# Turning an expert's gathered rows on VectorE instead of TensorE, in one inference step of a hybrid layer

## The chip, the cores and the metric

The kernel runs on 1 core of one Trainium2 chip. The metric is the device time of one execution in microseconds. A profiled execution gives the trace; its span runs from its first to its last instruction. TensorE does matrix products, VectorE, ScalarE and GpSimd do the rest, SyncE issues most loads. GpSimd issues indirect DMAs, whose rows are picked by a table of indices in SBUF.

## What is computed

One decoder layer over 1024 prompt tokens and 8 sample tokens of width 1024, in fp32: norm, a combined projection into attention and short convolution, an output projection, a residual add, and then a mixture of experts, a residual add and a final norm. The change touches the mixture of experts alone:

```python
lg = x @ w_rg + b_rg                      # 4 groups of experts: the best one
le = (x @ w_re + b_re)                    # 8 experts in that group: the best two
gates = softmax(top_v) * p_group[g_sel]
# each of 1032 tokens goes to 2 of 32 experts
hid = silu(xb @ w_gate[e]) * (xb @ w_up[e])   # 1024 -> 512
y = hid @ w_down[e]                           # 512 -> 1024
out = segment_sum(gate_s[:, None] * y, tok_s)
```

Each expert has 2 MB in each of w_gate, w_up and w_down; all 32 have 201 MB, which are read once.

## The kernel before

**Stages.** Projections and attention come first, then, tile of tokens by tile of tokens, the output projection, the norm and the router, and then 32 blocks, one an expert. A block has slots for 96 tokens, 64 in its head and 32 in its tail. A heavy block computes both, a light one its head alone (13 of 32 blocks; blocks 4 to 7 and the last four are light). The experts of the first four blocks are fixed (`FIRST = 4`); those of the others are sorted by load on VectorE while the first blocks run.

**Rows.** After the norm the rows of all tokens are stored in DRAM (`h2_rows`). `fetch` (L2561, issued at L2563 on GpSimd) gathers a block's rows into `x_rows`, 128 partitions of 4 KB at most, with an index per partition; an index out of bounds fetches nothing. The products want the rows turned, with the 1024 features on partitions. `turn_rows` (L1283) does it on TensorE by eight 128x128 transposes into PSUM (L1286), and ScalarE copies them to `xT` (`copy_rows`, L1657). Feature 128k + p stands in partition p of xT's k-th slice; `by_partition` lays the weights out on the host in the same way, 16 KB contiguous for each partition of an expert's matrix.

Block 0 is made ready in another way, to start sooner: rows of the tokens that were routed early are gathered and multiplied by the identity (`first_rows_fetched`, L1249); the rows of the last two tiles of tokens, still in SBUF, are added by products with 0/1 matrices (`first_rows_chosen`, L1257).

**Tables.** A 0/1 product on TensorE places each token's number into its expert's slot. From this VectorE makes index tables, `gidx` for the fixed blocks. `sort_experts` ranks the others, `table_by_rank` (L2225 to L2231) puts a table into order of rank: `gmid` (rows to gather) in block 1, `smid` in block 2, `smid_t` in block 3. `destinations` works out where the results go. The semaphore `sorted_in` counts finished tables.

**Order of work on each engine in block b.** TensorE: `gate_up(b)` (head L1302 and L1304, tail L1316), then block b-1's down projection (tail L1343, head L1360) with the turn of block b+1's rows and of block b's hidden rows (L1327 or L1333) between, then `gate_up(b+1)`. ScalarE: silu, copies. VectorE: `hidden_head` and `hidden_tail` (L2409, L2414), copies of results (L2426, L2430) and of the turned hidden rows (L2421); in early blocks the tables. GpSimd: when the rows of block b have been turned (`xT_ready`), it gathers those of block b+1 into the same buffer, and then sends block b-2's results to DRAM (L2573, L2568).

**Weights.** SyncE loads gate, up and down of each expert (`load_weights`, L787, two halves of 1 MB each) into a ring of nine buffers of 2 MB. The first eight matrices are loaded as SBUF comes free. The ninth (gate of block 3) waits until the rows of block 0 have been turned and until the gates are worked out (`gates_ready`, L804, set at L2342 on VectorE). VectorE does this after the count of each expert's tokens, which TensorE makes behind block 0's gate and up (`count_all`, L1233). Each later load waits for the matrix in its buffer to be used: for the end of a gate and up (L812, L814) or of a down projection (L810).

**End.** When block 30's gate and up are done, SyncE loads the rows of y of each token's first choice (L821), VectorE adds them (L2488), the second choices follow, and the final norm ends the kernel.

Of the kernel before, what the change touches and what calls it, by code (L numbers as in the profile page):

```python
# [9 lines left out]
I32 = mybir.dt.int32  # L10
# [4 lines left out]
P = 128  # L15
# [88 lines left out]
def by_partition(w):  # L104

    e, d, n = w.shape
    return w.reshape(e, d // P, P, n).transpose(0, 2, 1, 3).reshape(e * P, d // P * n)

def program(nc, a):  # L110
    with ExitStack() as ctx:
# [189 lines left out]
        gmid = pack("gidx_mid", [MID], I32)  # L301
# [12 lines left out]
        r_turn = at("r_turn", R_IS, [2, P])  # L314
        d_table, d_with_last, d_late = (scratch[:, 2 * NE * i:2 * NE * (i + 1)] for i in range(1, 4))
# [4 lines left out]
        xT = pack("xT", [KD, SLOTS])  # L320
        y_head = pack("y_halves", [D // 2])
        y_tail = pack("y_quarters", [QUART])
        r_tab = pack("r_tab", [3, NE])
        hT = [pack("hT1", [DE // P, P])]
        pack = Pack(SROW, SROW + 12 * DA)
# [19 lines left out]
        h2_d = nc.dram_tensor("h2_rows", [NTOK, D], F32, kind="Internal").ap()  # L345
        q_d = nc.dram_tensor("q_rows", [NS, DA], F32, kind="Internal").ap()
# [30 lines left out]
        sval_copied = sem("sval_copied")  # L377
        svalT_ready = sem("svalT_ready")
# [4 lines left out]
        sT_ready = sem("sT_ready")  # L383
        softmax_step = sem("softmax_step")
        sexp_ready = sem("sexp_ready")
        spT_ready = sem("spT_ready")
        spT_copied = sem("spT_copied")
# [76 lines left out]
        placed_in = sem("placed_in")  # L464
        placed_turned = sem("placed_turned")
# [189 lines left out]

        places_turned = bank(7)[:, 512 - 2 * NE:512].rearrange("p (x e) -> p x e", x=2)
# [38 lines left out]
        def _(sp):  # L695
# [29 lines left out]
            for t in range(3, len(tiles)):  # L725
# [4 lines left out]
                if t == MASK_AT:  # L730
                    sp.wait_ge(scored, NS + 1)
                    sp.wait_ge(sT_ready, 1)
                    sp.dma_start(amask, a["amask"]).then_inc(attention_in, 16)
# [135 lines left out]
        def _(pe):  # L869
# [63 lines left out]
            def sample_scores_turned():  # L933
                pe.wait_ge(scored, NS + 1)
                ps = bank(6)[0:64, :]
                for r in range(3):
                    nc.tensor.transpose(ps[:, r * P:(r + 1) * P], sscore[:, r, :], ident)
                nc.tensor.transpose(ps[:, 3 * P:3 * P + NS], sscore[0:NS, 3, :], ident[0:NS, 0:NS]
                                    ).then_inc(sT_ready, 1)

            def sample_probs_turned():
                pe.wait_ge(softmax_step, 2)
                ps = bank(7)
                for r in range(3):
                    nc.tensor.transpose(ps[:, r * 64:(r + 1) * 64], sprob[:, r * P:(r + 1) * P], ident[0:64, 0:64])
                nc.tensor.transpose(ps[0:NS, 192:256], sprob[:, 3 * P:3 * P + NS], ident[0:64, 0:64]
                                    ).then_inc(spT_ready, 1)

            def sample_values(b):
# [7 lines left out]
                if b == 0:  # L957
                    pe.wait_ge(spT_copied, 1)
                    pe.wait_ge(sval_clear, 1)
# [13 lines left out]
            def sample_values_turned():  # L973
                pe.wait_ge(sval_copied, 1)
                for b in range(NS):
                    ins = nc.tensor.transpose(bank(6, 2)[:, b * P:(b + 1) * P], sval[:, b, :], ident)
                ins.then_inc(svalT_ready, 1)
# [266 lines left out]
            def first_rows_fetched():  # L1244
# [3 lines left out]
                for k in range(KD):  # L1248
                    mm(bank(4 + k // 4)[:, (k % 4) * P:(k % 4 + 1) * P], xg_first[:, k * P:(k + 1) * P], ident, start=(k % 4 == 0), stop=True, skip_group_check=True)  # L1249

            def first_rows_chosen(p):
# [39 lines left out]
            def head_gate_up(f, n, gate, gate_in, up, up_in, uses, behind=None, warm=0):  # L1291
# [7 lines left out]
                for k in range(KD):  # L1299
                    if k % 4 == 0:  # L1300
                        pe.wait_ge(f.xT_done, 2 * n + (k // 4 + 1))
# [63 lines left out]
            def gate_up(b):  # L1365
                gate, up = weights_of("gate", b), weights_of("up", b)
                (gate_in, gate_uses), (up_in, up_uses) = landing_of("gate", b), landing_of("up", b)
                head_gate_up(first, b, gate, gate_in, up, up_in, (gate_uses, up_uses), {0: NT - 2, 4: NT - 1} if b == 0 else None,
                             3 if b == NE - 1 else 0)
# [6 lines left out]
            def turn_next_rows(b):  # L1376
                if b + 1 < NE:
# [30 lines left out]
            with pe.If(more > 0):  # L1408
                pe.wait_ge(first.y_out, 2 * NE)
                place_further()  # L1410
                with pe.Fori(0, more, 1) as o:
# [3 lines left out]
                    pe.wait_ge(first.rows_in, 16 * n + 16)  # L1415
                    turn_rows(first)
                    gate, up, w = by_rows(ring[2]), by_rows(ring[3]), by_hidden(ring[4])
                    head_gate_up(first, n, gate, more_in, up, more_in, (loads, loads))
# [1304 lines left out]
```

## Time and profile before

| | us |
|---|---|
| median of 3 runs | 1094.33 |
| lowest, highest | 1093.88, 1096.39 |
| profiled execution, span | 1093.2 |

| engine | busy us | share of the span |
|---|---|---|
| TensorE matmuls | 1060.0 | 97% |
| TensorE weight loads | 693.8 | 63% |
| VectorE | 439.5 | 40% |
| ScalarE | 281.0 | 26% |
| GpSimd | 130.7 | 12% |

The profiled execution's time is told by its span alone; the timed runs are 0.7 to 3.2 us longer than that. PE stands for TensorE's matmuls (their ends are modelled), PEld for its loads of the stationary operand, DVE for VectorE, ACT for ScalarE, POOL for GpSimd, SP for SyncE; a q behind a name means its queue of instructions. L12 is line 12 of the kernel before. "idle before, releaser" says what an engine waited for. In a chain of waits each step leads back to what released it. The granted clock of TensorE is given as a share of its full speed, and the DMA share is the mean busy share of the core's 16 DMA engines. Queue 1 of the DMA queues holds SyncE's loads, queue 0 what GpSimd issues.

### The profile page before, as it was taken

The page shows a single profiled execution, that of the slowest core. Times are in us where ns is not written, and L with a number is a line of the kernel's source. Part 1 is how long each engine was busy: PE and PEld are TensorE (multiplying, and loading weights), DVE is VectorE, ACT ScalarE, POOL GpSimd, SP SyncE. Part 2 cuts the span into 40 slices and gives each one's busy share as a digit, 9 for nine tenths or more (in the row PEclk, how much of TensorE's full clock was granted, in tenths as well). Part 3 has the DMA queues.
Part 4 walks back from the last instruction along what each step waited for, and adds up shares of the span by engine and source line. Part 5 has one row for each costly group of instructions (what it writes and reads, how often), then busy time and mean ns, then how long its engine had stood idle before and what let it go on. Part 6 is the DMA issues. An engine that isn't in the chain of part 4 may idle for free.

```text
span 1093.2 us, 19671 instructions
## 1 busy us (share of the span) xinstructions
PE 1060.0 (97%) x8116; PEld 693.8 (63%) x8116; DVE 439.5 (40%) x1092; ACT 281.0 (26%) x610; POOL 130.7 (12%) x167
## 2 busy tenths in 40 slices
PE   8999999999999999999999999999999999997987
PEld 6899999999976766888754433444434444443323
DVE  5414433343158756888864421212211111111156
ACT  7212223211127863223121111111111111111114
POOL 1002210002100000000011121121111112021110
PEclk9999999999999999999999999999999999999999
DMA  7215482624133006112989999999999999999987
GB/s 257 75 40 169 133 280 65 230 58 136 59 107 108 3 28 245 67 78 105 408 352 403 401 421 420 419 419 421 419 419 420 419 418 420 419 417 420 420 321 289
DMA packets 78894, 292.65 MB, mean 268 GB/s; under 512 B 10610, under 2 KB 35338, under 8 KB 53906
## 3 DMA queue, kind: packets, MB, share of 16 engines
q1 hardware_dynamic: 62674, 247.09, 56.9%
q0 software_dynamic: 14960, 40.03, 10.3%
q10 hardware_dynamic: 1168, 4.23, 1.0%
q8 instruction: 66, 1.08, 0.4%
q14 instruction: 26, 0.21, 0.1%
HBM read 274.29 MB, written 32.07 MB: 280 GB/s over the span
## 4 chain that ended last, share of the span: by engine, by line
PE 79%; DMA 11%; SPq 5%; DVE 3%; ACT 1%; issue 1%; DVEq 0%; ACTq 0%
PE psum L1302 14%; PE psum L928 9%; PE psum L930 8%; DMA expert_w<-in_w_up 8%; PE psum L929 8%; PE psum L1360 6%; PE psum L1316 5%; SPq L787 5%; PE psum L1062 3%; PE psum L1064 3%; PE psum L1063 3%; PE psum L1343 2%; DMA y_tile<-y_rows 2%; PE psum L1013 2%; PE psum L1286 2%; PE psum L1029 1%
## 5 line engine op out<-in xcount | busy, mean ns | idle before, releaser
L1302 PE MATMUL psum<-expert_w,xT 128*64 128x512 f32 x512 | 228.4, 599 | 10.1 <-DMA expert_w<-in_w_up 9.9
L1304 PE MATMUL psum<-expert_w,xT 128*64 128x512 f32 x512 | 228.6, 599 | 0.0
L928 PE MATMUL psum<-h_hi,w_hi 128*128 128x344 f32 (+2 forms) x576 | 185.8, 323 | 3.1 <-DVE h_lo L1825 3.0
L930 PE MATMUL psum<-h_hi,w_lo 128*128 128x344 f32 (+2 forms) x576 | 184.0, 319 | 0.0
L929 PE MATMUL psum<-h_lo,w_hi 128*128 128x344 f32 (+2 forms) x576 | 183.9, 319 | 0.0
L1302 PEld LDWEIGHTS psum<-expert_w,xT 128*64 128x64 f32 x512 | 68.9, 138 | 145.9 <-issue 143.6
L1360 PE MATMUL psum<-expert_w,hT 128*64 128x512 f32 x512 | 116.9, 598 | 0.9 <-DVE hT L2421 0.9
L928 PEld LDWEIGHTS psum<-h_hi,w_hi 128*128 128x128 f32 x576 | 108.2, 188 | 5.6 <-DVE h_lo L1825 3.9
L930 PEld LDWEIGHTS psum<-h_hi,w_lo 128*128 128x128 f32 x576 | 108.3, 188 | 0.0
L929 PEld LDWEIGHTS psum<-h_lo,w_hi 128*128 128x128 f32 x576 | 108.2, 188 | 0.0
L2409 DVE TENSOR_TENSOR hid<-psum,silu_gate 64x512 f32<-64x512 f32 x32 | 21.9, 683 | 199.2 <-ACT silu_gate L1664 188.9
L1664 ACT ACTIVATE silu_gate<-psum 64x512 f32<-64x512 f32 x32 | 19.0, 594 | 219.7 <-PE psum L1304 219.6
L1360 PEld LDWEIGHTS psum<-expert_w,hT 128*64 128x64 f32 x512 | 34.0, 136 | 61.5 <-issue 60.5
L1774 DVE TENSOR_TENSOR w_lo<-w_raw,w_hi 128x1024 fp32r<-128x1024 f32 x23 | 28.1, 1223 | 109.7 <-ACT w_hi L1486 109.7
L1316 PE MATMUL psum<-expert_w,xT 128*32 128x256 f32 x1216 | 69.5, 380 | 0.0
L1304 PEld LDWEIGHTS psum<-expert_w,xT 128*64 128x64 f32 x512 | 68.9, 138 | 0.0
L2430 DVE COPY y_halves<-psum 64x512 f32<-64x512 f32 x31 | 21.5, 695 | 110.4 <-PE psum L1360 110.4
L2563 POOL DMA_INDIRECT x_rows<-h_rows,gidx_mid x28 | 29.2, 1042 | 287.1 <-PE psum L1286 278.6
L1316 PEld LDWEIGHTS psum<-expert_w,xT 128*32 128x32 f32 x1216 | 37.6, 110 | 37.5 <-issue 14.6
L1062 PE MATMUL psum<-wo_hi,a_hi 128*128 128x512 f32 x128 | 55.8, 436 | 1.9 <-DVE xres L1989 1.9
L1064 PE MATMUL psum<-wo_lo,a_hi 128*128 128x512 f32 x128 | 50.8, 397 | 0.0
L1063 PE MATMUL psum<-wo_hi,a_lo 128*128 128x512 f32 x128 | 50.5, 395 | 0.0
(337 smaller groups left out, 1400.0 us busy)
## 6 DMA issues: line engine op xcount, KB each, us to landing
expert_w<-in_w_gate SPq DMA_DIRECT2D x64, 1024.0 KB, 25.8
expert_w<-in_w_up SPq DMA_DIRECT2D x64, 1024.0 KB, 27.9
expert_w<-in_w_down SPq DMA_DIRECT2D x64, 1024.0 KB, 27.4
w_raw<-in_w_in SPq DMA_DIRECT2D x24, 512.0 KB, 4.0
y_tile<-y_rows SPq DMA_DIRECT2D x16, 512.0 KB, 13.9
kv<-in_cache_k POOLq DMA_DIRECT2D x24, 256.0 KB, 4.1
kv<-in_cache_v POOLq DMA_DIRECT2D x24, 256.0 KB, 4.7
x_tile<-in_x_prompt SPq DMA_DIRECT2D x8, 512.0 KB, 5.6
```

What stands on the lines that cost most here:

```text
L787: sp.dma_start(ring[i % len(RING)][:, h * HALF:(h + 1) * HALF], a[f"w_{kind}"][where, h * HALF:(h + 1) * HALF]).then_inc(landed[i % len(RI ...
L928: mm(ps, wh[:, k, :], h_hi[:, k, cols], start=(k == 0), stop=False)
L929: mm(ps, wh[:, k, :], h_lo[:, k, cols], start=False, stop=False)
L930: ins = mm(ps, wl[:, k, :], h_hi[:, k, cols], start=False, stop=(k == KD - 1))
L1062: mm(out, hi, wo_hi[:, half, m, :], start=(n == 0), stop=False)
L1063: mm(out, lo, wo_hi[:, half, m, :], start=False, stop=False)
L1064: ins = mm(out, hi, wo_lo[:, half, m, :], start=False, stop=(n == MA - 1))
L1302: mm(bank(0)[0:HEAD, :], xT[:, k, 0:HEAD], up[:, k, :], start=(k == 0), stop=(k == KD - 1), skip_group_check=True)
L1304: ins = mm(bank(0)[HEAD:P, :], xT[:, k, 0:HEAD], gate[:, k, :], start=(k == 0), stop=(k == KD - 1), skip_group_check=True)
L1316: ins = mm(bank(1)[TAIL * g:TAIL * (g + 1), 0:QUART], xT[:, k, HEAD:SLOTS], w[:, k, q * QUART:(q + 1) * QUART], start=(k == 0), stop=(k == ...
L1360: ins = mm(bank(2)[HEAD * half:HEAD * (half + 1), :], hT[:, m, 0:HEAD], w[:, m, half * 512:(half + 1) * 512], start=(m == 0), stop=(m == D ...
L2563: gp.indirect_dma_start(xg, None, h2_d[0:known, :], bass.IndirectOffsetOnAxis(ap=idx, axis=0), bounds_check=known - 1, oob_is_err=False).t ...
```

## The change

- Weights: `by_turned_partition` replaces `by_partition` for gate and up on the host. Partition p holds features 8p to 8p + 7, and slice k of xT holds feature 8p + k. It is 16 KB contiguous in each partition, as before.
- Blocks 0 to 3 keep gather, transposes and copies, but each transpose reads every eighth element of the rows (`column_of_rows`), so that features come out in the new order. The same holds for L1249 and L1257 of block 0.
- Blocks 4 to 31: the rows are gathered as quarter rows of 1 KB. For each 32 slots one indirect DMA brings quarter q of slot i's row to partition 32q + i; a heavy block has three such DMAs, a light one two. VectorE turns them by one instruction in blocks of 32x32, straight into `xT`. TensorE's transposes and ScalarE's copies of these blocks are gone; TensorE's gate and up wait for `rows_turned`.
- Three index tables of quarter rows replace `gmid`. Two further products place the slots for them, VectorE computes them in block 1 (`quarters_of_rows`), and puts them into order in blocks 1 and 2; the two tables of destinations follow in block 3.
- GpSimd gathers block b+1's quarters when VectorE has turned block b's; the first such gather waits for all three tables. Some semaphores of the attention stage are merged to free their numbers.

```diff
+def by_turned_partition(w):
+    e, d, n = w.shape
+    return w.reshape(e * P, d // P * n)
...
+        thirds = [3 if x else 2 for x in heavy]
+        THIRDS_IN = [sum(thirds[FIRST:b + 1]) for b in range(NE)]
+        def column_of_rows(x, k):
+            return x[:, k:k + KD * (P - 1) + 1:KD]
...
                 for part in range(2):
-                    ins = mm(places_turned[:, part, :], r_turn[:, part, :], r_placed, start=True, stop=True,
+                    mm(places_turned[:, part, :], r_turn[:, part, :], r_placed, start=True, stop=True,
+                       skip_group_check=True)
+                    ins = mm(thirds_turned[:, part, :], r_turn_thirds[:, part, :], r_placed, start=True, stop=True,
                              skip_group_check=True)
...
-                    mm(bank(4 + k // 4)[...], xg_first[:, k * P:(k + 1) * P], ident, ...)
+                    mm(bank(4 + k // 4)[...], column_of_rows(xg_first, k), ident, ...)
...
-                             h2[p % 2][0:w, k * P:(k + 1) * P], chosen[p % 2][0:w, :], start=False, stop=True,
+                             column_of_rows(h2[p % 2][0:w, :], k), chosen[p % 2][0:w, :], start=False, stop=True,
...
-                                              xg[:, k * P:(k + 1) * P], ident)
+                                              column_of_rows(xg, k), ident)
...
             def gate_up(b):
+                if not fixed(b):
+                    pe.wait_ge(rows_turned, b + 1 - FIRST)
...
             def turn_next_rows(b):          # TensorE
-                if b + 1 < NE:
+                if fixed(b + 1):
...
+            for g in range(2):              # VectorE, before placed_in
+                vec.tensor_copy(r_turn_thirds[:, g, :].rearrange("p (q i) -> p q i", i=32),
+                                spread(ident)[:, g, :].unsqueeze(1).broadcast_to([P, 4, 32]))
...
+            def turn_next_rows(b):          # VectorE
+                dve.wait_ge(first.head_done, b + 1)
+                if heavy[b]:
+                    dve.wait_ge(first.tail_done, tails[b] + 1)
+                dve.wait_ge(quarters_in, 16 * THIRDS_IN[b + 1])
+                n = thirds[b + 1]
+                vec.transpose(xT[:, :, 0:32 * n].rearrange("p b (g i) -> p g b i", g=n),
+                              xg[:, 0:QUART * n].rearrange("p (g j b) -> p g b j", g=n, b=KD)
+                              ).then_inc(rows_turned, 1)
...
                 if heavy[b]:
                     hidden_tail(first, tails[b])
+                if FIRST <= b + 1 < NE:
+                    turn_next_rows(b)
...
                 if b == 1:
                     destinations()
+                    quarters_of_rows()
...
-                if b == 1:
-                    table_by_rank(gmid, r_tab[:, 0, :])
...
+                for whole, part in {1: ((gmid[0], 0),), 2: ((gmid[1], 3), (gmid[2], 4)),
+                                    3: ((smid, 1), (smid_t, 2))}.get(b, ()):
+                    table_by_rank(whole, r_tab[:, part, :])
                     vec.memset(r_mid, 0.0).then_inc(sorted_in, 1)
...
+            def fetch_quarters(b):
+                c = rank_at[b - FIRST]
+                for g in range(thirds[b]):
+                    gp.indirect_dma_start(xg[:, QUART * g:QUART * (g + 1)], None, h2_quarters[:, :],
+                                          bass.IndirectOffsetOnAxis(ap=gmid[g][:, c:c + 1], axis=0),
+                                          bounds_check=4 * NTOK - 1, oob_is_err=False).then_inc(quarters_in, 16)
...
-                if b + 1 < NE:
+                if b < FIRST:
                     pool.wait_ge(first.xT_ready, 2 * b + 2)
+                if b + 1 < FIRST:
+                    fetch(first, gidx[:, b + 1:b + 2])
+                elif b + 1 < NE:
                     if b + 1 == FIRST:
-                        pool.wait_ge(sorted_in, 3)
-                    fetch(first, column_of_block(b + 1, gidx, gmid))
+                        pool.wait_ge(sorted_in, 5)
+                    else:
+                        pool.wait_ge(rows_turned, b + 1 - FIRST)
+                    fetch_quarters(b + 1)
...
-        "w_gate": by_partition(x["w_gate"][0]), "w_up": by_partition(x["w_up"][0]),
+        "w_gate": by_turned_partition(x["w_gate"][0]), "w_up": by_turned_partition(x["w_up"][0]),
```

## Rows read from the trace of the kernel before

**Rows 1.** Windows of the expert stage: each engine's busy time, clock, DMA.
```profile
core 0: us, PE busy (x) PEld busy (x) DVE busy (x) ACT busy (x) POOL busy (x), PEclk, DMA share, GB/s
555.00:561.00 6.00, 6.00 (x54) 2.98 (x54) 2.99 (x19) 2.22 (x4) 2.16 (x3) 1.00 0.45 148
...
600.00:620.00 20.00, 20.00 (x172) 8.68 (x170) 8.72 (x18) 3.24 (x7) 4.10 (x5) 1.00 1.00 397
...
640.00:740.00 100.00, 100.00 (x724) 40.30 (x724) 17.62 (x34) 15.60 (x33) 17.28 (x17) 1.00 1.02 420
...
840.00:1030.00 190.00, 181.03 (x1348) 77.52 (x1342) 29.24 (x50) 28.64 (x61) 32.47 (x32) 0.98 1.02 419
```
**Rows 2.** Chain that ended last, late expert stage: start us, us, what.
```profile
848.53 28.30 DMA expert_w<-in_w_up
...
1031.40 20.42 DMA y_tile<-y_rows
```
**Rows 3.** Timeline before block 0's end: start us, us, engine, line, op, tiles.
```profile
542.88 1.95 PE L1249 MATMUL psum<-cst,x_rows_first 128*128 128x128 f32 x16
...
546.09 0.41 PE L1176 MATMUL psum<-r_both,cst 128*128 128x32 f32 x2 [0.40 <-DVE r_both L2046]
...
546.55 3.82 PE L1257 MATMUL psum<-chosen,h 128*128 128x128 f32 x32
...
559.19 0.19 DVE L2203 COPY r_count<-psum 128x32 f32<-128x32 f32 x1 [1.39 <-PE psum L1233]
...
560.37 0.18 DVE L2342 TENSOR_TENSOR gates<-r_choice,r 128x18 f32<-128x18 f32 x1
...
560.62 0.83 SPq L787 DMA_DIRECT2D expert_w<-in_w_gate  x2
```
**Rows 4.** Groups by form: count, busy us, mean ns, then idle before.
```profile
L1302 PE MATMUL psum<-expert_w,xT 128*64 128x512 f32 x512 | 228.4, 599 | 10.1 <-DMA expert_w<-in_w_up 9.9 <-ACT xT L1657 0.2
...
L1316 PE MATMUL psum<-expert_w,xT 128*32 128x256 f32 x1216 | 69.5, 380 | 0.0
...
L1286 PE MATMUL psum<-cst,x_rows 128*128 128x128 f32 x248 | 33.1, 276 | 0.0
...
L2421 DVE COPY hT<-psum 128x512 f32<-128x512 f32 x19 | 13.2, 692 | 1.8 <-PE psum L1327 0.8
...
L1007 PE MATMUL psum<-kT,qT 64*32 64x192 f32 x128 | 7.1, 510 | 0.8 <-DVE cT L1840 0.8
...
L1007 PE MATMUL psum<-kT,qT 64*32 64x64 f32 x128 | 3.5, 285 | 0.0
```
**Rows 5.** SyncE's loads, blocks 2 to 4; down loads' landing times by window.
```profile
600.68 0.82 SPq L787 DMA_DIRECT2D expert_w<-in_w_down  x2
611.89 0.86 SPq L787 DMA_DIRECT2D expert_w<-in_w_gate  x2
...
617.91 0.82 SPq L787 DMA_DIRECT2D expert_w<-in_w_down  x2
625.51 0.86 SPq L787 DMA_DIRECT2D expert_w<-in_w_gate  x2
...
expert_w<-in_w_down SPq DMA_DIRECT2D x2, 1024.0 KB, 13.0
...
expert_w<-in_w_down SPq DMA_DIRECT2D x2, 1024.0 KB, 13.3
```
**Rows 6.** DMA queues from 620 to 1040 us: packets, MB, share.
```profile
q1 hardware_dynamic: 22154, 161.26, 92.2%
q0 software_dynamic: 6851, 14.34, 8.9%
```
**Rows 7.** One table in order of rank; a gather's landing in us.
```profile
601.48 0.57 DVE L2225 TENSOR_TENSOR r_is_expert<-r_load_rank,cst 128x392 f32<-128x392 f32 x1
...
605.60 0.08 DVE L2468 MEMSET r_mid<- 128x28 f32 x1
...
x_rows<-h_rows,gidx_mid POOLq DMA_INDIRECT x28, 8.4
```

More of the change, by code:

```diff
@@ L320, in program @@
         xT = pack("xT", [KD, SLOTS])
+        y_head_at = pack.next
         y_head = pack("y_halves", [D // 2])
         y_tail = pack("y_quarters", [QUART])
-        r_tab = pack("r_tab", [3, NE])
+        r_tab = pack("r_tab", [5, NE])
         hT = [pack("hT1", [DE // P, P])]
+        gmid = [pack(f"quarter_idx_mid{g}", [MID], I32) for g in range(SLOTS // 32)]
+        r_turn_thirds = at("r_turn_thirds", y_head_at, [2, P])
         pack = Pack(SROW, SROW + 12 * DA)
@@ L1248, in first_rows_fetched @@
                 for k in range(KD):
[L1249 removed]
+                    mm(bank(4 + k // 4)[:, (k % 4) * P:(k % 4 + 1) * P], column_of_rows(xg_first, k), ident, start=(k % 4 == 0), stop=True, skip_group_check=True)
             def first_rows_chosen(p):
@@ L1299, in head_gate_up @@
                 for k in range(KD):
-                    if k % 4 == 0:
-                        pe.wait_ge(f.xT_done, 2 * n + (k // 4 + 1))
+                    if k % 4 == 0 and turned_by_pe is not None:
+                        pe.wait_ge(f.xT_done, 2 * turned_by_pe + (k // 4 + 1))
                     mm(bank(0)[0:HEAD, :], xT[:, k, 0:HEAD], up[:, k, :], start=(k == 0), stop=(k == KD - 1),
@@ L1367, in gate_up @@
                 (gate_in, gate_uses), (up_in, up_uses) = landing_of("gate", b), landing_of("up", b)
+                if not fixed(b):
+                    pe.wait_ge(rows_turned, b + 1 - FIRST)
                 head_gate_up(first, b, gate, gate_in, up, up_in, (gate_uses, up_uses), {0: NT - 2, 4: NT - 1} if b == 0 else None,
-                             3 if b == NE - 1 else 0)
+                             3 if b == NE - 1 else 0, b if fixed(b) else None)
                 if b == 0:
@@ L1414, in _ @@
                     t = pe.snap(o + TAILS)
-                    pe.wait_ge(first.rows_in, 16 * n + 16)
+                    x = pe.snap(o + FIRST)
+                    pe.wait_ge(first.rows_in, 16 * x + 16)
                     turn_rows(first)
                     gate, up, w = by_rows(ring[2]), by_rows(ring[3]), by_hidden(ring[4])
-                    head_gate_up(first, n, gate, more_in, up, more_in, (loads, loads))
+                    head_gate_up(first, n, gate, more_in, up, more_in, (loads, loads), turned_by_pe=x)
                     tail_gate_up(first, t, gate, up)
@@ L1527, in _ @@
                     act.wait_ge(spv_ready, 1)
-                    nc.scalar.copy(kv[:, 0, 0:NS * P], bank(4, 2)).then_inc(sval_copied, 1)
+                    nc.scalar.copy(kv[:, 0, 0:NS * P], bank(4, 2)).then_inc(sample_copied, 1)
                 if tiles.index((kind, i)) == TURN_AT + 2:
@@ L1656, in copy_rows @@
                     turned = bank(4 + half).rearrange("p (k i r) -> p k r i", k=4, i=32)
-                    nc.scalar.copy(xT[:, 4 * half:4 * half + 4, 0:slots].rearrange("p k (r i) -> p k r i", i=32),
-                                   turned[:, :, 0:slots // 32, :]).then_inc(f.xT_done, 1)
+                    nc.scalar.copy(xT[:, 4 * half:4 * half + 4, :].rearrange("p k (r i) -> p k r i", i=32),
+                                   turned[:, :, 0:SLOTS // 32, :]).then_inc(f.xT_done, 1)
             def silu_head(f, n):
@@ L1696, in _ @@
                     copy_tail_y(first, tails[b - 1])
-                if b + 1 < NE:
-                    copy_rows(first, b + 1, SLOTS if heavy[b + 1] else HEAD)
+                if fixed(b + 1):
+                    copy_rows(first, b + 1)
                 if b >= 1:
@@ L1713, in _ @@
                     t = act.snap(o + TAILS)
-                    copy_rows(first, n)
+                    copy_rows(first, act.snap(o + FIRST))
                     silu_head(first, n)
@@ L2305, in destinations, with quarters_of_rows @@
                 vec.tensor_copy(first_table(sidx), first_of_groups(r_tab[:, 1, :])).then_inc(sorted_in, 1)
+            def quarters_of_rows():
+                three = scratch[:, 0:3 * NE]
+                late, unused = scratch[:, 3 * NE:6 * NE], scratch[:, 6 * NE:9 * NE]
+                whole = r_whole_thirds
+                sort(vec.tensor_copy(whole[:, 2 * NE:3 * NE], places_turned[:, 1, :]))
+                sort(vec.tensor_copy(three, whole))
+                vec.tensor_scalar(late, three, float(NTOK), -float(NTOK), ALU.is_gt, ALU.mult)
+                sort(vec.tensor_scalar(unused, three, 0.0, DROP, ALU.is_equal, ALU.mult))
+                sort(vec.scalar_tensor_tensor(out=three, in0=three, scalar=-1.0, in1=late, op0=ALU.add, op1=ALU.add))
+                sort(vec.tensor_tensor(three, three, unused, ALU.add))
+                for g, part in enumerate((0, 3, 4)):
+                    ins = piece_of(r_tab[:, part, :], three[:, g * NE:(g + 1) * NE], 4, quarter_of)
+                sort(ins)
+            def turn_next_rows(b):
[7 more added lines that the diff above has]
+                              ).then_inc(rows_turned, 1)
             def list_blocks():
```

54 lines of the change are left out of this document (25 added, 29 removed).

## The prediction

> **What bounds the kernel now.** I read the windows first, because they show the stages side by side. In the expert stage TensorE shows hardly an idle microsecond (100 of 100 from 640 to 740 us, 181 of 190 later), and the weight queues none: from 640 to 740 us, and again from 840 to 1030 us, the 16 DMA engines are busy at a share of 1.02 and move 420 and 419 GB/s [rows 1]. The two stretches have different pace makers. The chain of waits runs through TensorE's matmuls up to about 840 us, and after that through loads that land some 30 us after their issue [rows 2]. That the rate is the same in both is what matters: the DMA engines never run dry after about 640 us, and the end of the chain hangs on them (a load of up weights, then first-choice rows of y that land at 1031.40 + 20.42 = 1051.8 us [rows 2], then a tail of 41 us that the change doesn't touch). An expert's weights are six loads of 1 MB [rows 5], 6.29 MB, which take 15.0 us at 420 GB/s. With 0.55 MB of gathered and sent rows a block (14.34 MB over 26 gathers' worth of blocks [rows 6]) a block costs the DMA engines 16.3 us. A heavy block costs TensorE 17.2 us: the same load is issued at 600.68 and 617.91 us [rows 5]. Light blocks are shorter, so that TensorE's mean is below 16.3.
>
> There are two places where the DMA engines are not full, and only there can the change move the end. One is a hole at 555 to 561 us, 148 GB/s at a share of 0.45 [rows 1]: the next gate load waits for the gates, which VectorE ends at 560.37 us, and is issued at 560.62 [rows 3]. The other is 600 to 620 us, at 397 GB/s [rows 1], where loads are issued when a heavy block ends.
>
> **The change part by part.** The profiled span is 1093.2 us; the timed runs lie 0.7 to 3.2 us above it (median 1094.33), so I add to both the same sum.
>
> *Taken away:* 28 turns of rows, each 8 transposes. All 31 turns keep TensorE busy for 33.1 us [rows 4], so at most 28/31 of that, 30 us, leaves TensorE, and as much ACT copying. Nearly all of it lies where DMA sets the end. I put it at zero; what covers it is the weight stream. Bounds: nothing, or the rival below.
>
> *Strided weights for TensorE in blocks 0 to 3.* This is the part that counts. The four fixed blocks keep TensorE's transposes, but now read every eighth element, 32 bytes apart, as the stationary operand. Block 0 does so in L1249 (16 passes in 1.95 us, 0.122 each) and L1257 (32 passes in 3.82 us, 0.119 each) [rows 3]. No row shows a strided stationary operand. The nearest is L1007, whose moving operand steps 16 bytes: 510 ns for 192 columns and 285 for 64, so 1.76 ns a column. Dense ones give (599 - 380)/256 = 0.86 ns (L1302 against L1316) [rows 4]. The ratio is 2.05. Bounds for the load of a strided operand are therefore 1 and 2.05 times the dense one. I take the upper, since that is the only strided row, at half the step. By the rule the sum is the one below; were the stationary side exempt, it would be the first rival's.
>
> Worked out: L1249 grows by 16 x 0.122 x 1.05 = 2.0 us, of which 0.4 goes into TensorE's wait for VectorE before L1176 [rows 3]; L1257 by 32 x 0.119 x 1.05 = 4.0. Together 5.6 us. Everything after is in a row: block 0's matmuls, the count (L1233, whose copy VectorE awaits with 1.39 us idle), the gates, the load at 560.62 [rows 3]. The hole gets 5.6 us longer, and a stream that is full afterwards doesn't make it up. Bounds 0 and 6.0. Two further copies of 128x128 on VectorE ahead of the count lie in that 1.39 us idle (each under the 0.69 of a 128x512 copy [rows 4]): nothing.
>
> *Turns of blocks 1 to 3:* 33.1 us over 31 turns is 1.07 us a turn [rows 4], which at 2.05 becomes 2.2, so 1.1 us more. Two further matmuls of two passes each in block 0, priced like four passes of a turn (1.07/8 each), are 0.5 us. Loads issued at the ends of blocks 1 to 3 come later by 1.1, 2.2 and 3.3 us and the 0.5. Ahead of them stand 600.68 + 13.0 - 611.89 = 1.8 us of earlier loads [rows 5]. So between nothing and 3.8 us of new hole; I take the middle, 1.9.
>
> *More software DMAs:* three gathers for each of 15 heavy blocks and two for 13 light ones, 43 more, each 16 completions. From 620 to 1040 us queue 0 needs 8.9% for 14.34 MB, while by queue 1's price (92.2% for 161.26 MB) it would need 8.2% [rows 6]: 0.7% of 420 us, 2.9 us, is overhead of some 70 DMAs and their shorter pieces. So 43 more cost 0 to 2.9 us; I take 0.9. The Trainium skill (DMA: Bandwidth & Descriptors, Why small descriptors are slow) has a fixed 3 cycles beside each piece's 32-byte beats; for 1 KB against 4 KB pieces that is 7% of the 7.4 MB gathered (28/32 of 2064 rows of 4 KB), at 420 GB/s an estimate of 1.2 us, and the sum would be 0.3 higher.
>
> *VectorE:* a turn of 512 or 768 elements a partition. No row shows one. Nearest is a 128x512 copy, 0.69 us [rows 4]; with strided reads perhaps twice that. VectorE is busy 17.6 of 100 us [rows 1], and TensorE is at the down projection meanwhile: nothing. Queued behind it on VectorE are copies of y and of the turned hidden rows, which TensorE wants a gate and up later. The index tables, some 2 us in block 1 and the second table in block 2, are nothing by themselves.
>
> *Block 4's rows are late:* the gather now waits for three index tables. One takes from 601.48 to 605.60, 4.1 us [rows 7]; the two in block 2 end at 609.7, two gathers are issued by 611.8 and land 8.4 us after the second's issue [rows 7], at 619.2, turned at 620. The down projection ahead of block 4 ends at 617.91, where the load waiting for it is issued [rows 5], and 0.9 earlier without a turn; so TensorE stands 3 us, and block 4's end (the load issued at 625.51) moves as far. The load before it lands at 617.91 + 13.3 = 631.2, 5.7 us later [rows 5]: covered, nothing; without cover 3 us.
>
> Sum: 5.6 + 1.9 + 0.9 = 8.4 us. Span 1101.6, timed 1102.7. The lower ends give 1094.3; the upper 6.0 + 3.8 + 2.9 + 3 = 15.7, so 1110.
>
> **Rivals.** *No price on strided weights.* Then the start costs nothing and only 0.5 + 0.9 remain: 1095.7. For it: no row shows a penalty on the stationary side, and L1007 runs in narrow tiles that may cost by themselves. Against: the slope over columns, which leaves fixed costs out.
>
> *Faster: TensorE was the pace maker.* Place: blocks 4 to 17, up to about 840 us, where the chain is TensorE's. There 13 turns of 1.07 us, some 14 us, would come off: 1080. It decides if the DMA engines can take more than 420 GB/s. Against it: 420 and 419 GB/s whether TensorE or the loads pace [rows 1].
>
> *Slower still: the gather is the loop.* A block's gathers are issued when the rows before have been turned, so three issues, the landing and the turn must fit into a block. At 2.1 + 8.4 + 1 + about 1 of waits that is 12.5 us. If the three land one after another, 25 us. It decides from 16.3 us up; 1 us above it costs 15 us in 15 heavy blocks: 1109 with nothing else. Against: 70 software DMAs of about 8 us in 420 us can't have gone singly.
>
> That the change doesn't do what it says: not likely to matter, as the TensorE time it removes is covered anyway.
>
> **How the numbers follow.** Forecast 0.48, its own range 1098 to 1106; no price 0.30 (1094 to 1097); TensorE as pace maker 0.10; gather loop 0.12. What a measurement can tell from no change is 0.2%, 2.2 us: 1092.1 to 1096.5. Faster: 0.10 and 0.03 of the no-price case, 0.13. Same: 0.22 of that case. Slower: 0.48 + 0.05 + 0.12 = 0.65. The range 1093.5 to 1107 leaves out 0.13 below and half of the gather case, 0.06, above.
>
> **What would show it.** Passes of L1249 and L1257 near 0.24 us instead of 0.12, the gate load after the gates near 566 instead of 560.6, and 420 GB/s unchanged after 640 us: right. Passes at 0.12: the first rival. A rate above 425 GB/s between 640 and 840: the second. TensorE waiting for VectorE's turn in most heavy blocks, with the DMA share below 1: the third. TensorE's wait for weights should grow by some 25 us, since the time taken off it has nowhere to go.

## The result and the profile after

The changed kernel takes 1105.54 us (median of 4 runs, 1105.17 to 1108.0) against 1094.11 for the kernel before: a ratio of 1.011, 95% interval 1.0092 to 1.0128, so 10.1 to 14.0 us slower. The profiled execution has a span of 1103.5 us, 10.3 more than before.

The page of the changed kernel shows at once that TensorE's work did go (1060.0 us busy before) and that it bought nothing: the chain that ended last runs through fewer matmuls and more loads (before: PE 79%, SPq 5%).

```profile
PE 1048.2 (95%) x7896; PEld 680.8 (62%) x7896; DVE 486.0 (44%) x1150; ACT 257.3 (23%) x554; POOL 174.4 (16%) x210
...
PE 68%; SPq 16%; DMA 10%; DVE 3%; issue 2%; ACT 1%; DVEq 0%; POOL 0%; POOLq 0%; ACTq 0%
```

The windows of the expert stage, in the columns of [rows 1] (engines' busy time, granted clock, DMA share, GB/s):

```profile
555.00:561.00 6.00, 6.00 (x32) 2.59 (x32) 3.19 (x26) 1.00 (x1) 0.00 (x0) 1.00 0.05 16
561.00:565.00 4.00, 4.00 (x42) 2.26 (x42) 2.67 (x16) 2.22 (x4) 2.15 (x3) 1.00 0.29 82
600.00:620.00 20.00, 20.00 (x172) 8.87 (x173) 10.46 (x23) 2.83 (x6) 4.08 (x4) 1.00 0.96 375
640.00:740.00 100.00, 97.44 (x668) 36.41 (x666) 29.24 (x50) 10.42 (x20) 31.52 (x31) 0.98 1.01 414
840.00:1030.00 190.00, 171.65 (x1308) 68.23 (x1304) 45.65 (x63) 19.61 (x39) 50.90 (x50) 0.97 1.02 417
```

Three things are to be seen. The hole ahead of the gates, 148 GB/s from 555 to 561 us before, is now almost empty (16 GB/s) and lasts to 565. The stretch around 610 us has 375 instead of 397 GB/s. And the long plateau is lower, 414 and 417 GB/s where it was 420 and 419, at the same share of 1.01 to 1.02.

The timeline around block 0's start answers to [rows 3] (start us, us, engine, line):

```profile
541.42 3.84 PE L1267 MATMUL psum<-cst,x_rows_first 128*128 128x128 f32 x16
...
546.33 7.86 PE L1275 MATMUL psum<-chosen,h 128*128 128x128 f32 x32
...
563.01 0.19 DVE L2227 COPY r_count<-psum 128x32 f32<-128x32 f32 x1 [1.02 <-PE psum L1249]
...
564.19 0.18 DVE L2392 TENSOR_TENSOR gates<-r_choice,r 128x18 f32<-128x18 f32 x1
...
564.43 0.83 SPq L803 DMA_DIRECT2D expert_w<-in_w_gate  x2
```

L1267 and L1275 are L1249 and L1257 of before. Their passes take 3.84/16 = 0.240 us and 7.86/32 = 0.246. The load moves from 560.62 to 564.43. This execution was 1.5 us ahead when the stage began (L1249 started at 542.88 before), so the hole itself grew by 3.8 + 1.5 = 5.3 us. Such a step of 1.5 us, between about 410 and 440 us, stands in some executions of either kernel and is absent from others, so it isn't the change's: from 405 to 445 us the granted clock is 0.96 in the profile before and in a second one of the changed kernel, and 1.00 in this one and in two variants of the kernel before.

What TensorE waits for from 560 us on (line, releaser, us in total, times, longest):

```profile
PE psum L1320 <- DMA expert_w<-in_w_up: 29.3, 11, 5.9
...
PE psum L1320 <- DVE xT L2353: 3.0, 1, 3.0
```

Of the some 30 us that the turns took, 19.4 turned into waits for up weights (9.9 before), 3.0 into one wait for VectorE, and some 10 into slower matmuls. The latter is read from the groups, beside L1302 of [rows 4]: 238.3 us instead of 228.4, since the granted clock is at its lower level (1.2 of 2.4 GHz) for a while after a wait.

```profile
L1320 PE MATMUL psum<-expert_w,xT 128*64 128x512 f32 x512 | 238.3, 620 | 32.5 <-DMA expert_w<-in_w_up 29.3 <-DVE xT L2353 3.0 <-ACT xT L1678 0.2
```

### The profile page after: what moved, and what is told of

The parts are those of the page before. It is cut to its first block, busy times and chain, and to the rows that moved or that the text cites. A ratio compares the mean times of both kernels' runs of the same rounds, so it can differ in the third digit from the quotient of the medians.

```text
span 1103.5 us, 19347 instructions
## 1 busy us (share of the span) xinstructions
PE 1048.2 (95%) x7896; PEld 680.8 (62%) x7896; DVE 486.0 (44%) x1150; ACT 257.3 (23%) x554; POOL 174.4 (16%) x210
## 3 DMA queue, kind: packets, MB, share of 16 engines
q0 software_dynamic: 14336, 40.04, 10.3%
q8 instruction: 65, 1.06, 0.4%
## 4 chain that ended last, share of the span: by engine, by line
PE 68%; SPq 16%; DMA 10%; DVE 3%; issue 2%; ACT 1%; DVEq 0%; POOL 0%; POOLq 0%; ACTq 0%
SPq L803 15%; PE psum L1320 10%; PE psum L944 8%; PE psum L946 8%; PE psum L945 8%; DMA expert_w<-in_w_up 8%; PE psum L1334 3%; PE psum L1378 3%; PE psum L1078 3%; PE psum L1080 3%; PE psum L1079 3%; PE psum L1029 2%; DMA y_tile<-y_rows 2%; PE psum L1045 1%; PE psum L1023 1%
## 5 line engine op out<-in xcount | busy, mean ns | idle before, releaser
L1320 PE MATMUL psum<-expert_w,xT 128*64 128x512 f32 x512 | 238.3, 620 | 32.5 <-DMA expert_w<-in_w_up 29.3
L1322 PE MATMUL psum<-expert_w,xT 128*64 128x512 f32 x512 | 238.5, 620 | 0.0
L1320 PEld LDWEIGHTS psum<-expert_w,xT 128*64 128x64 f32 x512 | 70.9, 142 | 175.1 <-issue 169.7
L2621 POOL DMA_INDIRECT x_rows<-h_rows,quarter_idx_mid x71 | 72.2, 1016 | 302.0 <-DVE xT L2353 238.9
L1322 PEld LDWEIGHTS psum<-expert_w,xT 128*64 128x64 f32 x512 | 70.9, 142 | 0.0
```

What stands on the lines that cost most here:

```text
L1320: mm(bank(0)[0:HEAD, :], xT[:, k, 0:HEAD], up[:, k, :], start=(k == 0), stop=(k == KD - 1), skip_group_check=True)
L1322: ins = mm(bank(0)[HEAD:P, :], xT[:, k, 0:HEAD], gate[:, k, :], start=(k == 0), stop=(k == KD - 1), skip_group_check=True)
L2621: gp.indirect_dma_start(xg[:, QUART * g:QUART * (g + 1)], None, h2_quarters[:, :], bass.IndirectOffsetOnAxis(ap=gmid[g][:, c:c + 1], axis= ...
```

## The experiments

**The strided read, taken out and put in alone.** The first kernel keeps everything of the change but gives the fixed experts' weights their old layout.

```diff
+    for x in range(FIRST):                       # by_turned_partition
+        turned[x * EPG * P:x * EPG * P + P] = by_partition(w)[x * EPG * P:x * EPG * P + P]
-   column_of_rows(xg_first, k)                   # L1267; L1275 and blocks 1 to 3 alike
+   xg_first[:, k * P:(k + 1) * P]
```

> The changed kernel, but the gate and up weights of the four fixed experts keep the old layout and blocks 0 to 3 read their rows contiguously; the rest stays (overflow blocks, which this data doesn't have, aren't adapted). Theory A (TensorE's strided stationary operand lengthens the DMA hole ahead of the gates, and the full weight stream can't make that up): L1267's and L1275's passes go from 0.24 us back to 0.12, the gate load after the gates is issued some 5.3 us earlier, and the time falls by about 5.3 us, 1105.5 to 1100 (1099 to 1101.5). Theory B (what was lost lies in the gathers and VectorE's turns of the loop; a late start is made up later): the load moves by 5.3 us all the same, the time stays within 1.5 us of 1105.5.

Measured: 1099.95 us (ratio to before 1.0052, 1.0034 to 1.0070). Its timeline has the passes at 0.12 us again, with the same early start of the stage as in the changed kernel, and the load 5.28 us earlier:

```profile
541.42 1.95 PE L1272 MATMUL psum<-cst,x_rows_first 128*128 128x128 f32 x16
...
545.09 3.82 PE L1280 MATMUL psum<-chosen,h 128*128 128x128 f32 x32
...
559.15 0.83 SPq L808 DMA_DIRECT2D expert_w<-in_w_gate  x2
```

The second kernel is the kernel before with the layout and the strided reads alone.

```diff
-   xg[:, k * P:(k + 1) * P]                      # L1286; L1249 and L1257 alike
+   column_of_rows(xg, k)
-        "w_gate": by_partition(x["w_gate"][0]), "w_up": by_partition(x["w_up"][0]),
+        "w_gate": by_turned_partition(x["w_gate"][0]), "w_up": by_turned_partition(x["w_up"][0]),
```

> The kernel before, with only the layout of the gate and up weights and the strided reads changed, in all 32 turns: no quarter rows, no turn on VectorE. Theory A: block 0 pays the same, 1094.1 + 5.3 = 1099.4 (1098 to 1101). The transposes of the other 31 blocks: the strided load grows from 140 to about 190 ns, as in blocks 1 to 3 of the changed kernel, and stays beside the matmul before it, so nothing; were each to cost double, 1.1 us a turn, TensorE would wait less for weights later and the end would still move by less than 1 us more. Theory B: 1094 to 1096.

Measured: 1099.67 us (1.0050, 1.0032 to 1.0067). Its timeline and its group of transposes:

```profile
541.10 3.86 PE L1259 MATMUL psum<-cst,x_rows_first 128*128 128x128 f32 x16
...
546.01 7.86 PE L1267 MATMUL psum<-chosen,h 128*128 128x128 f32 x32
...
564.12 0.83 SPq L797 DMA_DIRECT2D expert_w<-in_w_gate  x2
```

```profile
L1296 PE MATMUL psum<-cst,x_rows 128*128 128x128 f32 x248 | 34.4, 282 | 0.0
L1296 PEld LDWEIGHTS psum<-cst,x_rows 128*128 128x128 f32 x248 | 30.0, 192 | 9.4 <-issue 9.4
```

Both agree with theory A: the strided products of block 0 cost 5.3 us, the stream doesn't make it up, and theory B falls. The other 31 turns read the same stride and take 34.4 us where they took 33.1 [rows 4]: nothing that counts.

**TensorE's turns cut, nothing else.**

```diff
-                    turn_rows(first)
+                    turn_rows(first, range(KD) if fixed(b + 1) else (3, 7))
```

> The kernel before, where TensorE does only the fourth and the eighth of the eight transposes of a turn in blocks 4 to 31 (so six slices of xT hold other rows). That takes 28 x 6 transposes, 28/31 x 6/8 x 33.1 = 22 us, off TensorE, and changes nothing else. Theory A (weight stream sets the end): within 1.5 us of 1094.1; TensorE's wait for up weights grows from 9.9 us to 25 or more. Rival (TensorE paces blocks 4 to 17): 13 turns x 1.07 x 6/8 = 10 us less, 1084.

Measured: 1093.7 us (0.9993, 0.9977 to 1.0009), so no change. TensorE's wait grew, though to 20.3 us and not 25; most of the rest went into the lower clock (0.97 from 660 to 1040 us, 0.99 before), and the stream kept its 419 GB/s. Of the two windows the first is the kernel before:

```profile
PE psum L1302 <- DMA expert_w<-in_w_up: 20.3, 8, 5.2
```

```profile
660.00:1040.00 380.00, 370.10 (x2868) 157.19 (x2864) 64.58 (x114) 59.71 (x126) 62.88 (x62) 0.99 1.02 419
```

```profile
660.00:1040.00 380.00, 359.66 (x2711) 143.64 (x2710) 64.55 (x114) 57.42 (x126) 62.35 (x62) 0.97 1.02 419
```

**The same pair with a shorter stream.** If the stream hides the gain, the gain must show once the stream is out of the way. The same edit was made to either kernel:

```diff
+                    n = 64 if h and kind == "down" and i >= len(RING) else HALF
-                    sp.dma_start(ring[i % len(RING)][:, h * HALF:(h + 1) * HALF], ...
+                    sp.dma_start(ring[i % len(RING)][:, h * HALF:h * HALF + n], ...
```

> The kernel before with a shorter weight stream: of the down weights from the fourth block on, the second half (1 MB) is not loaded (64 columns of it are), so that down products use an older half there. A block then loads 5.3 MB, 12.5 us at 420 GB/s, and with rows about 13.9 us of the DMA engines' time, less than TensorE's 14.9 us mean. Theory A (weights set the end in the kernel before): TensorE becomes the bound, its wait for up weights nearly goes, and the time falls by what TensorE waited, some 10 to 15 us: 1082 (1078 to 1087). If TensorE had been the bound already: 1092 or more.

> The changed kernel with the same shorter stream. Theory A: with the stream out of the way the change's 28 turns, 30 us less of TensorE, count: 1064 (1058 to 1072), 12 to 24 us faster than the kernel before with the same loads, and TensorE still waits for weights. Rival (the loop of gather, landing and VectorE's turn is as long as a block): TensorE waits for VectorE's turn instead, and the time is within 5 us of the other, 1080 or more.

Measured: 1082.02 us for the kernel before (0.9887, 0.9870 to 0.9903) and 1063.57 for the changed one (0.9731, 0.9713 to 0.9748). With these loads the change is 18.5 us faster. In neither does TensorE wait for up weights, so the expected remaining wait in the second was wrong: TensorE is the bound in both. The window from 660 to 1040 us, the kernel before first:

```profile
660.00:1040.00 380.00, 379.21 (x2924) 157.49 (x2920) 66.34 (x118) 60.88 (x128) 62.89 (x62) 1.00 0.92 366
```

```profile
660.00:1040.00 380.00, 375.99 (x2802) 145.05 (x2799) 116.78 (x164) 44.50 (x87) 108.28 (x106) 1.00 0.96 383
```

TensorE is busy throughout at the upper clock (2.4 GHz) and the DMA share is below 1. Of the waits for VectorE's turn (3.1 us, 2 times, longest 2.7) nearly all is one, so the loop of gather and turn is no limit even at this pace.

**More software DMAs that move nothing.**

```diff
+                    if not fixed(b + 1):
+                        for empty in range(2):
+                            gp.indirect_dma_start(nothing[empty], None, h2_d.rearrange("r (x c) -> (r x) c", c=NE),
+                                                  ..., bounds_check=0, oob_is_err=False).then_inc(first.rows_in, 16)
                     fetch(first, column_of_block(b + 1, gidx, gmid))
```

> The kernel before, where GpSimd issues two more gathers for each block from the fifth on, ahead of the real one, with the same indices, of which all but index 0 are out of bounds: 56 more software DMAs that move nearly nothing. Rate theory 1 (a software DMA has a fixed price for the stream, whatever it moves; the changed kernel's 43 more cost 2.7 us between 660 and 1050 us, where it moves 416 GB/s and not 419): 416 GB/s or less here too, 56/43 x 2.7 = 3.5 us more, 1097.8. Rate theory 2 (the price lies in the many 1 KB pieces that the quarter gathers move): 419 GB/s and 1094 to 1095.

Measured: 1097.14 us (1.0026, 1.0011 to 1.0040), 2.7 us more, and the lower plateau of the changed kernel:

```profile
660.00:1040.00 380.00, 368.64 (x2868) 156.55 (x2865) 64.22 (x114) 59.30 (x126) 109.03 (x107) 0.99 1.02 416
```

So a software DMA has a price of its own of about 2.7/56 = 0.05 us of the stream; 43 of them are 2.1 us (0.9 to 3.4 by the interval). The lower rate of the changed kernel, read as 416 against 419 GB/s over 390 us, is 2.8 us. That leaves some 0.7 us for the 1 KB pieces, and inside the interval it may be nothing. The bytes moved tell it more finely than the times do (the table under "The sum"): from 660 to 1030 us the 46 empty gathers of that stretch cost the stream 1.41 MB, 3.4 us at 420 GB/s or 0.07 us each, and the changed kernel's 40 more gathers cost 1.11 MB, 2.6 us. By this nothing is left for the pieces. Nor does the price go with the packets of queue 0: in that stretch they are 5945 before, 7399 with the empty gathers and 5488 in the changed kernel.

**Block 4's late rows, mended twice.** First by moving tables forward:

```diff
-                for whole, part in {1: ((gmid[0], 0),), 2: ((gmid[1], 3), (gmid[2], 4)),
-                                    3: ((smid, 1), (smid_t, 2))}.get(b, ()):
+                for whole, part in {1: ((gmid[0], 0), (gmid[1], 3), (gmid[2], 4)),
+                                    2: ((smid, 1), (smid_t, 2))}.get(b, ()):
```

> The changed kernel, with all three index tables of quarter rows put in order in block 1 and the two tables of destinations in block 2, so that block 4's gather need not wait for block 2's tables (issued at 614.8 us). Theory A: the gather goes out at about 602 us, TensorE's 3 us wait for VectorE's turn before block 4 goes, and with it about 2 us of the stream between 615 and 660 us: 1105.5 to 1103.5 (1102.5 to 1104.5). Rival C (block 4's stall is covered by loads already queued, as the prediction had it): no change, within 1 us of 1105.5. Rival D (4.1 us more of tables delay block 2's hidden rows, TensorE and its loads by as much): 1106 to 1109.

Measured: 1107.29 us (1.0126, 1.0095 to 1.0157), within its interval the changed kernel's time, and where rival D had it. The wait at block 4 is gone, and rival D's has taken its place:

```profile
603.68 0.63 PE L1345 MATMUL psum<-cst,hid 128*128 128x128 f32 x4 [3.87 <-DVE hid L2464]
604.15 1.64 PE L1304 MATMUL psum<-cst,x_rows 128*128 128x128 f32 x8
```

VectorE's tables hold up the hidden rows of block 2 for 3.87 us, and the next eight transposes take 1.64 us instead of 1.05, at a granted clock of 0.68. Then by waiting for less, beside the changed kernel run again on the same chip:

```diff
-                        pool.wait_ge(sorted_in, 5)
+                        pool.wait_ge(sorted_in, 4)
```

> The changed kernel, where block 4's gather waits for four finished tables and not five: it is light and needs the first two tables of quarter rows alone; the third is ready before the first heavy block's gather is issued. No work is moved. Theory A: the two gathers go out some 4 us earlier, at 610.8 us, TensorE's 3 us wait for VectorE's turn goes, and with it the half clock that follows it; 2 us of the stream come back and nothing else changes: 1103.5 against 1105.5 for the changed kernel. Rival C (covered anyway): within 0.7 us of the changed kernel.

> The changed kernel again, unaltered, on the same chip as the two before: 1105.5 (1104.5 to 1107). It gives their differences without those between chips.

Measured: 1104.75 us (1.0098, 1.0081 to 1.0116) and 1104.83 (1.0101, 1.0081 to 1.0120). The wait is gone from the trace, and 620 to 660 us move a little more, but the time doesn't show it. Rival C forecast that, but with intervals of some 2 us either way theory A's 2 us isn't excluded. The two stretches, the changed kernel first, then the mended one:

```profile
620.00:640.00 20.00, 17.05 (x97) 5.54 (x94) 13.99 (x29) 2.48 (x5) 6.32 (x6) 0.91 0.99 397
640.00:660.00 20.00, 20.00 (x96) 6.55 (x92) 6.78 (x16) 1.76 (x3) 5.23 (x6) 1.00 1.01 410
```

```profile
620.00:640.00 20.00, 20.00 (x120) 6.87 (x118) 14.83 (x37) 2.12 (x4) 8.64 (x8) 1.00 1.01 407
640.00:660.00 20.00, 20.00 (x100) 6.82 (x98) 5.65 (x8) 2.35 (x4) 7.13 (x7) 1.00 1.02 417
```

(10 + 7) x 20/420 = 0.8 us of the stream, less than the runs can tell.

**Both repairs together** (the edits of the first kernel and of the last):

> The changed kernel with both repairs: the four fixed experts' weights in the old layout with contiguous reads, and block 4's gather waiting for two tables only. Theory A (the losses are separate holes of one stream, so they add): 1105.5 - 5.3 - 2 = 1098.2; what is left above the kernel before is the price of 43 more software DMAs, 2.7 us, and about 1 us of the tail. If the quarter gathers were free: 1094.5.

Measured: 1098.59 us (1.0036, 1.0019 to 1.0052). As expected the hole's share is back, and what remains, 3.9 us by the ratio (2.1 to 5.7; 4.9 by the medians), holds the software DMAs' 2.1 to 2.8. It stays slower than the kernel before, and no version tried that computes the whole result is faster than that.

**Two tries on block 0's products with the identity.** In the kernel before, and in the changed kernel with its strided reads, they became transposes:

```diff
-   mm(..., xg_first[:, k * P:(k + 1) * P], ident, start=(k % 4 == 0), stop=True, skip_group_check=True)
+   mm(..., xg_first[:, k * P:(k + 1) * P], ident, start=(k % 4 == 0), stop=True, skip_group_check=True, is_transpose=True)
```

> The kernel before, with the eight products of block 0's fetched rows with the identity (L1249, 16 passes, 1.95 us) as transposes, which take one pass each: 8 passes of 0.11 us, some 0.95 us. Theory A: block 0, the gates and the load that waits for them come 1.0 us earlier, and nothing later gives it back: 1093.1 (1092.5 to 1093.8). Rival (L1176 waits for VectorE all the same and half of it goes there): 1093.6.

> The changed kernel, where the eight products of block 0's fetched rows with the identity (L1267, 16 strided passes, 3.84 us) are transposes of the same strided reads: 8 passes. Theory S (the strided load costs in the two-pass fp32 product alone; the transposes of blocks 1 to 3 show 0.11 us a pass for the same reads): L1267 takes about 1.0 us. Of the 2.8 us gained up to 1.2 goes into TensorE's wait for the fetched rows, so 1103.2 (1102.5 to 1104), against 1105 for the changed kernel. Theory T (every strided stationary operand costs double, and the transposes of blocks 1 to 3 only hid it): 8 passes at 0.24, 1.9 us, and 1104.

Measured: 1095.55 us (1.0010, 0.9998 to 1.0022) and 1103.56 us (1.0080, 1.0057 to 1.0103). The first gains nothing. Eight passes do take 1.06 us instead of sixteen at 1.95, but in the profiled execution TensorE waited for the fetched rows:

```profile
544.07 1.06 PE L1249 MATMUL psum<-cst,x_rows_first 128*128 128x128 f32 x8 [1.21 <-DMA x_rows_first<-h_rows,gi_s]
```

The second's time is within its interval of either theory. In its profiled execution the eight passes took 1.78 us at a granted clock of 0.60, after a wait. The second profile of the changed kernel shows what the strided product, two passes each, does after such a wait (1.29 us, clock 0.66 and then 0.51):

```profile
544.36 1.78 PE L1267 MATMUL psum<-cst,x_rows_first 128*128 128x128 f32 x8 [1.56 <-DMA x_rows_first<-h_rows,gi_s]
```

```profile
544.40 4.16 PE L1267 MATMUL psum<-cst,x_rows_first 128*128 128x128 f32 x16 [1.29 <-DMA x_rows_first<-h_rows,gi_s]
```

It takes 4.16 us there and 3.84 at the upper clock, and its load 336 and 335 ns. A contiguous product, in the kernel before with the shorter stream, goes from 1.95 to 3.65 us after a wait of 1.36 (clock 0.52 to 0.55), and its load from 192 to 333 ns. So the strided load of the product is as long at either clock. Theory S has 1.05/0.60 = 1.75 us for the eight passes here, theory T half of 4.16, 2.1. The 1.78 us speak for S, though not by much; the load in these transposes, 230 ns against the products' 336, does so more clearly.

## Why the prediction was right, and where its terms were off

**The bound** was right, and with it the claim that 28 turns off TensorE are worth nothing: 1093.7 us with most of them cut alone, 18.5 us for the whole change once the stream is shortened. The rival in which TensorE paces is out. TensorE's wait for weights grew by 19.4 us and not by the 25 that the prediction named: some 10 us went into the lower clock after waits, which it didn't have.

**The strided operand** (5.6 us forecast): 5.3 by the timeline, 4.9 to 5.6 by the time with it undone (1104.83 and 1105.54 to 1099.95), 5.4 by it alone (1094.3 to 1099.67). The passes came at 0.240 and 0.246 us, near the 0.24 that the prediction named, and the first rival (no price) is out. There is luck in the size: the ratio of 2.05 came from the columns of a moving operand, while what grew is the load of the stationary one, by 335/192 = 1.74. Of the 1.89 us that L1267 grew, 0.65 and not 0.4 went into the gap ahead of L1275, which grew by 4.04: 5.28 us. The load was at 564.4 and not 566 mainly because the stage began 1.5 us early. The Trainium skill (Advanced Engine Details and Errata, SBUF Cachelines) has a penalty for accesses that each touch another 16-byte line of SBUF; it holds here for the load of a stationary operand in the products of block 0, where the load takes 335 ns instead of 192. In the transposes it rises too, from 140 to 192 ns, but there it stays beside the matmul.

**The turns of blocks 1 to 3** (1.9 us forecast): the step that failed. The prediction carried the ratio 2.05 over from products to transposes. Eight strided transposes take 1.05 us:

```profile
568.97 1.05 PE L1304 MATMUL psum<-cst,x_rows 128*128 128x128 f32 x8
```

The loads of blocks 1 to 3 stay the same distance behind those of before (581.97, 598.95 and 616.18 against 577.70, 594.70 and 611.89: 4.3 each). Only the 0.5 us of the further place products is seen, as 4.3 against the 3.8 of the first load. With the layout alone, which has no such products, the second load follows the first after 17.10 us, as before (17.08; here 17.54).

**More software DMAs** (0.9 us forecast, bounds 0 to 2.9): mis-sized. 2.8 us by the rate and 2.6 by the bytes, near the upper bound. The prediction expected "420 GB/s unchanged after 640" and had 414 to 417. The price was argued from the queue's share; it doesn't stand there (9.2% for 14.79 MB in the changed kernel from 620 to 1040 us, against 8.9% for 14.34 in [rows 6], the same per MB), but in everybody's rate: queue 1 needs 91.8% for 159.13 MB where it needed 92.2% for 161.26, 0.9% more per MB. The Trainium skill's rule on small pieces (DMA: Bandwidth & Descriptors, Why small descriptors are slow) gave an estimate of 1.2 us; no run here isolates it, and the empty gathers leave no room for it that can be told.

**Block 4's rows** (nothing forecast, 3 us of wait): the wait is there to the digit, with some luck. The first gather goes out at 614.83 and not at 609.7, TensorE is done with the down projection at 621.28 and not at 617.0, and VectorE's turn starts 6.9 us after the second gather's issue, where 8.4 were put for the landing.

```profile
624.24 0.64 PE L1320 MATMUL psum<-expert_w,xT 128*64 128x512 f32 x1 [2.96 <-DVE xT L2353]
...
625.48 1.06 PE L1320 MATMUL psum<-expert_w,xT 128*64 128x512 f32 x1
```

What it missed is the clock after it: matmuls of 0.59 us take up to 1.06 while the granted clock is 0.57 from 624.3 to 628.3 us. So the load that had 5.7 us in hand is issued at 633.80, 8.3 behind before and not 4.3 + 3.0 = 7.3, and the cover is nearly used up: the load ahead of it is issued at 621.33 and, with the 13.3 us of [rows 5], lands at about 634.6. In the timed runs it still is nothing that can be told. By the bytes below the stretch from 600 to 660 us lost 1.5 to 2.4 us, so the prediction's "covered, nothing" was too little.

**VectorE and the gather loop:** right. A turn takes 1.1 us for 512 elements a partition and 1.6 for 768:

```profile
L2353 DVE STREAM_TRANSPOSE xT<-x_rows 128x768 f32<-128x768 f32 x15 | 23.7, 1580 | 0.9 <-DMA x_rows<-h_rows,quarter_idx_mid 0.6
L2353 DVE STREAM_TRANSPOSE xT<-x_rows 128x512 f32<-128x512 f32 x13 | 14.4, 1105 | 7.0 <-DMA x_rows<-h_rows,quarter_idx_mid 6.8
```

The three gathers are issued 1.3 us apart and land after 6.2, and TensorE waits for VectorE once. That rival is out.

**The sum** (8.4 us forecast, 11.4 measured, 10.1 to 14.0). What the DMA engines moved in three stretches shows where the time went:

| MB moved | 541 to 600 us | 600 to 660 us | 660 to 1030 us |
|---|---|---|---|
| kernel before | 22.47 | 24.65 | 155.14 |
| changed kernel | 20.44 | 23.65 | 154.03 |
| changed kernel again | 19.90 | 24.02 | 154.03 |
| block 4's gather waiting for four tables | 20.48 | 24.29 | 154.06 |
| both repairs | 22.55 | 24.55 | 154.05 |
| layout and strided reads alone | 20.62 | 24.62 | 155.10 |
| empty gathers | 22.45 | 24.61 | 153.73 |

Each of these moves 292.6 to 292.7 MB in all, so what is missing in a stretch, at 420 GB/s, is about the time that the stream lost there. The two profiles of the changed kernel lost 4.8 and 6.1 us at the hole, 2.4 and 1.5 from 600 to 660 us, and 2.6 on the plateau: 9.9 and 10.3 us. The layout alone pays the first (4.4 us) and next to nothing after it; both repairs leave the last alone. With block 4's wait mended the middle stretch still loses 0.9 us.

So that the measured time came out above 8.4 and yet inside the range is partly luck: one term was too large (1.9 us for turns that cost nothing beyond 0.5) and two too small (0.9 for software DMAs that cost 2.1 to 2.8, nothing for block 4, around which the stream lost 1.5 to 2.4). The 1 to 1.5 us left are within the interval. Part may lie in the end: the sixteen products L1450 there took 9.95 us in the profile after and 8.80 before, but the same line takes 7.11 in the changed kernel's second profile and 10.18 with the mended wait, at granted clocks of 0.71, 0.81, 1.00 and 0.69. That is a scatter of 3 us in single executions, and no run ties it to the change.

## What to carry to other kernels

Ask what the busiest engine's time is worth before taking any off it: where a stream runs at its plateau in the stretches that the engine paces and in those that it doesn't, nothing is to be had, and what lengthened a hole of the stream, here by 5.3 us, was paid in full. A layout that serves the new path is read by the old paths too; here four experts out of 32 kept the old path and paid half of the loss, and leaving these four in the old layout gives it back. Splitting one gather into three costs the stream 0.05 to 0.07 us for each DMA added; gathers that move nothing cost as much.

## What the runs showed of the hardware

- A stationary operand read in steps of 32 bytes doubles a two-pass fp32 product (0.12 to 0.24 us a pass; load 192 to 335 ns), while a transpose of the same read keeps its 0.13 us (load 140 to 192 ns).
- At a granted clock of 0.51 to 0.66 the strided load of that product takes the same time (336 ns), while the contiguous one goes from 192 to 333 ns: sixteen passes take 4.16 us strided and 3.65 contiguous, against 3.84 and 1.95 at the upper clock.
- 56 gathers that move nearly nothing lower the whole stream from 419 to 416 GB/s at the same DMA share; 46 of them cost it 1.41 MB in 370 us.
- A wait of 3 us costs TensorE more than its length: after it the granted clock is 0.57 over 4 us, and matmuls of 0.59 us take up to 1.06.
